# Cross attention in a fused two-block kernel: the last fold in other PSUM banks, the last turn behind the projection's first unit, two weight splits moved

## The chip, the cores and the metric

The kernel runs on one core of one Trainium2 chip. Its time is the device time of one execution in microseconds (us). Beside it stands one execution recorded by the hardware profiler; all times of instructions come from that one, counted from the start of its span.

## What is computed

The reference is two transformer-like blocks in float32 over 1024 tokens of width 1024. The first block mixes by retention and a state-space branch, then attends to 256 memory rows, then normalizes; the second block has four mixers and a feed-forward part. What the change touches is the cross attention at the end of the first block:

```python
qa = (h2 @ xa_wq[l]).reshape(B, L, XA_HEADS, XA_DH)      # 4 heads of 256
ka = (m @ xa_wk[l]).reshape(B, M, XA_HEADS, XA_DH)       # M = 256
va = (m @ xa_wv[l]).reshape(B, M, XA_HEADS, XA_DH)
s = jnp.einsum('blhd,bmhd->bhlm', qa, ka) * XA_DH ** -0.5
p = jax.nn.softmax(s, axis=-1)
o = jnp.einsum('bhlm,bmhd->blhd', p, va).reshape(B, L, XA_HEADS * XA_DH)
x = x + o @ xa_wo[l]
...
x = first_block(x, mem, ...); return second_block(x, ...)
```

## The kernel before

Every large product is made of three passes of float32r matmuls: an operand is split into a high part (a rounded copy) and a low part (what is left), and hi x hi, hi x lo and lo x hi are added up in PSUM. A weight arrives in halves in RAW; POOL writes the high part W_HI, and either POOL or DVE writes the low part W_LO (`dve_low_part`, L416: a split below). PSUM has 8 banks of 512 float32 columns per partition.

The cross attention folds the values into the output projection. For each head, and each half of the projection's 1024 columns, va (256 memory rows) is multiplied by that head's 256 rows of xa_wo, in 12 matmuls. That makes 8 folds (0 to 7). Their results replace those rows of W_HI and W_LO, so that the projection `xo` multiplies the attention's shares by folded weights. Folds 0 to 3 make up the first column block of `xo`, folds 4 to 7 the second.

The tokens are worked in 8 tiles of 128 rows (TT = 8). Each tile t has its chain over the engines, and fold n = t goes beside it:

- `scores(t)` on TensorE (PE, L1962): 16 matmuls into banks 0 and 1 for an even tile, 2 and 3 for an odd one; needs the query tile QTL and, from tile 2 on, that the exponentials of tile t - 2 are done (xa_e).
- `greatest(t)` on VectorE (DVE): the maximum over the memory rows (L2029) and its negative multiple (L2031).
- `probabilities(t)` on ScalarE (ACT): four exponentials with their sums, from the scores' banks into PM (L2006).
- `shares(t)` on DVE: the reciprocal of the sums (L2036) and the product into PM (L2037).
- `values(t)` on PE (L1976): fold t into banks 6 and 7. From the second on it waits for xw_lo(t), that DVE has read the fold before out of these banks.
- `folded_hi(t)` on ACT (L2013) and `folded_lo(t)` on DVE (L2043): the fold's high and low parts into W_HI and W_LO.
- `turn(t)` on PE (L1985): eight transposes of the shares into banks 4 and 5, after xa_p (shares) and xa_lo(t) (the turn before has been read).
- ACT's OP_HI (L2021) and DVE's OP_LO (L2055) take the turned shares as the projection's operand.

Each engine has its own fixed order, written out in `pe_attention`, `act_attention` and `dve_attention`. PE: scores 0, scores 1, then for each t values, turn, scores t + 2. ACT: probabilities t + 1, folded_hi t, OP_HI t. DVE: shares t + 1, folded_lo t, OP_LO t, greatest t + 2. Two splits of the second half of xa_wo (the weights that folds 4 to 7 need) are mixed into DVE's order by `together`. It takes several step lists, each yielding the time (in units) of its next step, and always runs the earliest. With `yield t` between shares t + 1 and folded_lo t, and the splits' times 0.5 and 1.5, the splits lie between shares 2 and folded_lo 1, and between shares 3 and folded_lo 2:

```python
together(dve_attention(dve, chain), dve_split_later(dve, "xo", (0.5, 1.5), skip=2))
dve.wait_ge(*x_in(48))
```

After the attention PE runs `xo` (`pe_gemm_steps`, matmuls at L518): 16 units, 8 token tiles for each of two column blocks, 24 matmuls each, in banks 0, 1, 2, 3, 0 and so on. A unit waits until its bank is free, its tile's operand is written (xa_lo) and, at the first unit of a column block, until that block's folds are written (xw_lo 4 and 8). DVE adds each unit to X (L580), which frees the bank. X shares its place in SBUF with the attention's buffers, so SP (the DMA queue) loads it again only after the last OP_LO (`sp.wait_ge(*xa_lo(TT))`, L3812), and DVE's adds wait for it (x_in). Then come a norm in place, the next norm and the second block's products, all in PE's order of units.

Of the kernel before, what the change touches and what calls it, by code (L numbers as in the profile page):

```python
# [133 lines left out]
def build(nc, I, out):  # L134
# [1804 lines left out]
    def dve_memory_values(dve):  # L1939
        g = gemms["xv"]  # L1940
        for n, (b, a, _, width) in enumerate(g.units):
# [3 lines left out]
            nc.vector.tensor_tensor(VL2[k // 4][:, k % 4, :], PS[:, unit_bank[g.first + n], 0:width],  # L1945
                                    VH[:, k, :].bitcast(F32), ALU.subtract).then_inc(*bank_dve.by(1))

    def xw_slot(n):

        return (gemms["xo"].first_block + n // XH) % 2, slice(2 * (n % XH), 2 * (n % XH) + 2)  # L1950

    def pe_attention(pe):
        T = nc.tensor
        g = gemms["xv"]

        def scores(t):
            pe.wait_ge(*xa_q[t % 2](16 * (t // 2 + 1)))
            if t >= 2:
                pe.wait_ge(*xa_e(4 * (t - 1)))
            for h in range(XH):  # L1960
                for k in range(2):
                    ins = T.matmul(PS[:, 2 * (t % 2) + h // 2, (h % 2) * MEM:(h % 2 + 1) * MEM],  # L1962
                                   QTL[:, t % 2, 2 * h + k, :], KA[:, 2 * h + k, :], start=k == 0, stop=k == 1)
            ins.then_inc(*xa_s.by(1))

        def values(n):
            slot, ks = xw_slot(n)
            pe.wait_ge(*w_split(2 * (gemms["xo"].first_block + n // XH) + n % XH // 2 + 1))
            if n:
                pe.wait_ge(*xw_lo(n))  # L1970
            for m in range(2):
                cols = slice(m * P, (m + 1) * P)
                for i in range(3):
                    for k in range(ks.start, ks.stop):
                        v = VL2[k // 4][:, k % 4, cols] if i == 2 else VH[:, k, cols]
                        ins = T.matmul(PS[:, 6 + m, :], v, (W_LO if i == 1 else W_HI)[:, slot, k, :],  # L1976
                                       start=i == 0 and k == ks.start, stop=i == 2 and k == ks.stop - 1)
            ins.then_inc(*xw_mm.by(1))

        def turn(t):  # L1980
            pe.wait_ge(*xa_p(t + 1))
            if t:
                pe.wait_ge(*xa_lo(t))
            for c in range(8):
                ins = T.transpose(PS_T(4)[:, c, :], PM[:, t % 2, c // 2, (c % 2) * P:(c % 2 + 1) * P], ident)  # L1985
            ins.then_inc(*xa_t.by(1))

        pe.wait_ge(*bank_act(gemms["xk"].free1_act))
        pe.wait_ge(*bank_dve(g.free0_dve + 6))
        scores(0)  # L1990
        pe.wait_ge(*bank_dve(g.free1_dve))
        scores(1)
        for t in range(TT):
            values(t)
            turn(t)
            if t + 2 < TT:
                scores(t + 2)

    def act_attention(act):

        def probabilities(t):
            act.wait_ge(*xa_nm(t + 1))
            if t >= 2:
                act.wait_ge(*xa_t(t - 1))
            for h in range(XH):
                act.activation(PM[:, t % 2, h, :], PS[:, 2 * (t % 2) + h // 2, (h % 2) * MEM:(h % 2 + 1) * MEM],  # L2006
                               ACT.Exp, bias=XST[:, t % 2, 1, h:h + 1], scale=SCALE,
                               accum_out=XST[:, t % 2, 2, h:h + 1]).then_inc(*xa_e.by(1))

        def folded_hi(n):  # L2010
            slot, ks = xw_slot(n)
            act.wait_ge(*xw_mm(n + 1))
            act.activation(W_HI[:, slot, ks, :], PS[:, 6:8, :], ACT.Copy).then_inc(*xw_hi.by(1))  # L2013

        probabilities(0)
        for t in range(TT):
            if t + 1 < TT:
                probabilities(t + 1)
            folded_hi(t)
            act.wait_ge(*xa_t(t + 1))  # L2020
            act.activation(OP_HI[:, :, t * P:(t + 1) * P], PS_T(4), ACT.Copy).then_inc(*xa_hi.by(1))  # L2021

    def dve_attention(dve, chain):
        V = nc.vector

        def greatest(t):
            st_ = XST[:, t % 2]
            dve.wait_ge(*xa_s(t + 1))
            chain(V.tensor_reduce(st_[:, 0, :], PS[:, 2 * (t % 2):2 * (t % 2) + 2, :]  # L2029
                                  .rearrange("p b (h m) -> p (b h) m", h=2), AX.X, ALU.max))  # L2030
            V.tensor_scalar(st_[:, 1, :], st_[:, 0, :], -SCALE, None, ALU.mult).then_inc(*xa_nm.by(1))  # L2031

        def shares(t):
            st_ = XST[:, t % 2]
            dve.wait_ge(*xa_e(4 * (t + 1)))
            chain(V.reciprocal(st_[:, 3, :], st_[:, 2, :]))  # L2036
            V.tensor_tensor(PM[:, t % 2], PM[:, t % 2], st_[:, 3, :].unsqueeze(2).to_broadcast([P, XH, MEM]),  # L2037
                            ALU.mult).then_inc(*xa_p.by(1))

        def folded_lo(n):  # L2040
            slot, ks = xw_slot(n)
            dve.wait_ge(*xw_hi(n + 1))
            V.tensor_tensor(W_LO[:, slot, ks, :], PS[:, 6:8, :], W_HI[:, slot, ks, :].bitcast(F32), ALU.subtract)\  # L2043
             .then_inc(*xw_lo.by(1))

        greatest(0)
        greatest(1)
        shares(0)
        for t in range(TT):
            if t + 1 < TT:  # L2050
                shares(t + 1)
            yield t
            folded_lo(t)
            dve.wait_ge(*xa_hi(t + 1))
            V.tensor_tensor(OP_LO[:, :, t * P:(t + 1) * P], PS_T(4), OP_HI[:, :, t * P:(t + 1) * P].bitcast(F32),  # L2055
                            ALU.subtract).then_inc(*xa_lo.by(1))
            if t + 2 < TT:
                greatest(t + 2)
        yield TT


    inplace = sem("inplace")
# [1717 lines left out]
    with nc.Block() as block:  # L3780
# [95 lines left out]
        def _(dve):  # L3876
# [11 lines left out]
                     dve_norm_tiles(dve, 2, chain, TT), dve_memory(dve, chain),  # L3888
                     dve_split_later(dve, "xk", (24.6, 25.15, 32.6, 33.0)), dve_split_later(dve, "xv", (34.9, 35.3, 36.95, 37.35)),
                     paced(dve_memory_values(dve), XV_START, XK_UNIT), dve_split_later(dve, "xo", (39.3, 39.8)))  # L3890
            together(dve_attention(dve, chain), dve_split_later(dve, "xo", (0.5, 1.5), skip=2))
            dve.wait_ge(*x_in(48))
            together(dve_gemm_add_steps(dve, "xo"), dve_norm_inplace_tiles(dve, 3, chain, TT),
                     dve_norm_tiles(dve, 4, chain, TT + 2), dve_split_later(dve, "pch", (22.4, 22.9)))
# [11 lines left out]
        @block.tensor  # L3906
        def _(pe):
            together(pe_norm1(pe), one_after_other(
                pe_gemm_steps(pe, "u", operand=(op_lo_done, turned_base(1)), first_hi=op_hi_done), 2 * TT, one_after_other(
                    pe_gemm_steps(pe, "qk"), 2 * TT, pe_gemm_steps(pe, "v"))),  # L3910
                     later(TABLES, pe_s5_tables(pe)), later(2 * TT + TABLES, pe_s5_in(pe)))
            pe.wait_ge(*consts_in(32))
            pe_gemm(pe, "gret")
            together(pe_gemm_steps(pe, "gs5"), pe_s5_y(pe))
            together(one_after_other(pe_gemm_steps(pe, "glu", ready=[(la_lo, KT - 1)], last_tile=la_lo(KT),
                                                   second_half=la_lo(2 * KT)), 2 * TT,
                                     pe_gemm_steps(pe, "out_s5", operand=(la_lo, 2 * KT))), pe_retention(pe))
            together(one_after_other(pe_gemm_steps(pe, "out_ret", operand=(r_lo, 0), banks=[(r_g, TT)]), 2 * TT,
                                     pe_gemm_steps(pe, "xq", operand=(op_lo_done, turned_base(2)))),
                     pe_norm_tiles(pe, 2, TT), pe_memory(pe),  # L3920
                     paced(pe_gemm_steps(pe, "xk", banks=[(op_lo_done, turned_base(0) + MEM // P)]), XK_START, XK_UNIT),
                     paced(pe_gemm_steps(pe, "xv"), XV_START, XK_UNIT))
            pe_attention(pe)
            together(one_after_other(pe_gemm_steps(pe, "xo", ready=[(xa_e, 4 * TT)], operand=(xa_lo, 0), folded=xw_lo), 2 * TT,
                                     pe_gemm_steps(pe, "pa", operand=(op_lo_done, turned_base(4)))),
                     pe_norm_tiles(pe, 4, TT + 2))
            together(pe_gemm_steps(pe, "pch"), pe_sgu(pe))
            together(pe_gemm_steps(pe, "ptok", passes_from=2 * TT), pe_conv(pe), pe_delta_gates(pe), pe_gla_gates(pe),
                     pe_delta_decay_first(pe), pe_delta_prepare(pe, 0, (20, 20.6, 21.2, 21.8, 22.4)))
            pe.wait_ge(*bank_act(gemms["ptok"].free1_act))  # L3930
            together(pe_delta_head(pe), pe_delta_next(pe), pe_delta_tail(pe), pe_gla(pe))
            together(pe_gemm_steps(pe, "out2", operand=out2_operand, banks=[(dn["u"], 2 * NPAIR)], low_apart=True), pe_ffn(pe), pe_norm5(pe),
                     pe_last_tail(pe), pe_last_gla(pe))
# [29 lines left out]
```

## Time and profile before

| | us |
|---|---|
| time, median of 3 runs (2456.63, 2457.57, 2464.69) | 2457.57 |
| the profiled execution's own time | 2458.69 |
| its span | 2456.8 |
| PE busy (matmul) | 2375.2 (97%) |
| DVE busy | 1451.3 (59%) |
| ACT busy | 679.2 (28%) |
| POOL busy | 193.3 (8%) |

A line of a time line has the start, the duration, the engine, the line in the kernel, the operation with what it writes and reads, and the count of instructions merged into it. In brackets stands how long the engine was idle before, and what ended that. Instructions of one engine overlap a little: the next may start before the end of the one ahead is recorded. PE's ends are modelled. The granted clock is TensorE's, as a share of full speed (1.00 is 2.4 GHz, 0.50 is 1.2 GHz).

### The profile page before, as it was taken

Reading aid. Unit: us, or ns where it says so; the run is one execution under the profiler, and the core shown is the slowest. Engines: PE = TensorE matmul, PEld = TensorE weight load, DVE = VectorE, ACT = ScalarE, POOL = GpSimd, SP = SyncE. Lnnn points to the kernel's source line nnn. Section 1 sums busy time; section 2 is a strip of 40 time slices with the busy share of each in tenths; the row PEclk is TensorE's granted clock in tenths of the full one; section 3 lists DMA queues with packets and bytes.
Section 4 is the critical chain, followed back from the end, with each engine's and each line's share of the span. In section 5 each row is a group of like instructions: output and inputs, shape, how many; then the busy total and the mean of one; then the engine's idle time right before and its main releaser. Section 6 shows DMA issues by size and latency. Waiting matters only on the chain.

```text
span 2456.8 us, 35223 instructions
## 1 busy us (share of the span) xinstructions
PE 2375.2 (97%) x14746; PEld 1979.8 (81%) x14746; DVE 1451.3 (59%) x2462; ACT 679.2 (28%) x1096; POOL 193.3 (8%) x89
## 2 busy tenths in 40 slices
PE   7999999999999999999999999889999999999998
PEld 5887888887878788978887887777888888888887
DVE  5785259928886241461622552765566657777777
ACT  4211122124221021140423335441244432122123
POOL 1000000000000240201100000001000000000000
PEclk9999999999999999999999999999999999999999
DMA  7345652255576515432052352222155556434442
GB/s 232 124 142 177 208 177 104 90 185 180 169 235 213 197 56 214 134 111 86 35 201 79 132 182 65 74 76 104 43 172 188 180 200 218 139 136 137 134 145 91
DMA packets 269201, 354.30 MB, mean 144 GB/s; under 512 B 34961, under 2 KB 159858, under 8 KB 269042
## 3 DMA queue, kind: packets, MB, share of 16 engines
q1 hardware_dynamic: 236066, 301.56, 37.0%
q10 hardware_dynamic: 32976, 50.48, 5.5%
q8 instruction: 117, 1.92, 0.3%
q14 instruction: 42, 0.34, 0.0%
HBM read 244.93 MB, written 107.05 MB: 143 GB/s over the span
## 4 chain that ended last, share of the span: by engine, by line
PE 77%; DVE 11%; DMA 4%; ACT 3%; issue 3%; SPq 1%; ACTq 0%; DVEq 0%
PE PS L518 24%; PE PS L521 17%; PE PS L3369 16%; PE PS L3449 9%; DVE W_LO L416 1%; PE PS L697 1%; DMA LAR<-ret_d 1%; PE PS L2579 1%; DMA x_d<-X 1%; PE PS L1319 1%; PE PS L1182 1%; PE PS L2574 1%; PE PS L1315 1%; DVE T L982 1%; DMA CB<-pch_d 1%
## 5 line engine op out<-in xcount | busy, mean ns | idle before, releaser
L518 PE MATMUL PS<-W_HI,OP_HI 128*128 128x512 f32 (+1 forms) x1152 | 292.6, 396 | 3.2 <-DVE XO L1507 3.2
L518 PE MATMUL PS<-W_LO,OP_HI 128*128 128x512 f32 (+1 forms) x1152 | 279.1, 384 | 1.3 <-DVE W_LO L416 1.3
L518 PE MATMUL PS<-W_HI,OP_LO 128*128 128x512 f32 (+1 forms) x1152 | 279.0, 384 | 0.0
L451 POOL TENSOR_SCALAR W_HI<-RAW 128x2048 fp32r<-128x2048 f32 (+1 forms) x66 | 132.8, 2024 | 1531.1 <-PE PS L518 680.5
L518 PEld LDWEIGHTS PS<-W_LO,OP_HI 128*128 128x128 f32 x1152 | 212.6, 188 | 45.1 <-DVE W_LO L416 1.7
L518 PEld LDWEIGHTS PS<-W_HI,OP_LO 128*128 128x128 f32 x1152 | 212.6, 188 | 42.7 <-issue 0.5
L518 PEld LDWEIGHTS PS<-W_HI,OP_HI 128*128 128x128 f32 x1152 | 208.9, 191 | 46.7 <-issue 3.6
L547 ACT ACTIVATE OST<-PS 128x512 f32<-128x512 f32 (+2 forms) x152 | 85.8, 564 | 439.6 <-PE PS L521 240.2
L416 DVE TENSOR_TENSOR W_LO<-RAW,W_HI 128x2048 fp32r<-128x2048 f32 (+1 forms) x58 | 139.0, 2413 | 81.0 <-POOL W_HI L451 61.7
L521 PE MATMUL PS<-OP_HI,W_HI 128*128 128x512 f32 x704 | 179.1, 396 | 0.0
L521 PE MATMUL PS<-OP_HI,W_LO 128*128 128x512 f32 x704 | 174.2, 389 | 0.0
L521 PE MATMUL PS<-OP_LO,W_HI 128*128 128x512 f32 x704 | 174.1, 389 | 0.0
L521 PEld LDWEIGHTS PS<-OP_HI,W_LO 128*128 128x128 f32 x704 | 132.2, 188 | 27.9
L521 PEld LDWEIGHTS PS<-OP_LO,W_HI 128*128 128x128 f32 x704 | 132.1, 188 | 27.4
L521 PEld LDWEIGHTS PS<-OP_HI,W_HI 128*128 128x128 f32 x704 | 129.1, 188 | 27.2 <-issue 0.7
L3599 DVE TENSOR_TENSOR X<-X,PS 128x512 f32<-128x512 f32 x176 | 114.5, 682 | 16.0 <-PE PS L3449 14.8
L580 DVE TENSOR_TENSOR X<-X,PS 128x512 f32<-128x512 f32 x48 | 32.7, 685 | 130.8 <-PE PS L518 117.8
L3449 PE MATMUL PS<-WD_HI,A_HI 128*128 128x512 f32 x352 | 108.4, 389 | 0.0
L3449 PE MATMUL PS<-WD_HI,A_LO 128*128 128x512 f32 x352 | 108.4, 389 | 0.0
L3449 PE MATMUL PS<-WD_LO,A_HI 128*128 128x512 f32 x352 | 108.3, 389 | 0.0
L3576 DVE TENSOR_TENSOR WRL<-RAW,WRH 128x1024 fp32r<-128x1024 f32 x77 | 93.1, 1221 | 16.7 <-ACT WRH L3461 16.7
L3461 ACT ACTIVATE WRH<-RAW 128x1024 fp32r<-128x1024 f32 x77 | 78.0, 1052 | 85.1 <-DVE RAW L3568 74.3
(529 smaller groups left out, 3734.1 us busy)
## 6 DMA issues: line engine op xcount, KB each, us to landing
RAW<-in_w_gate_up SPq DMA_DIRECT2D x88, 512.0 KB, 5.6
RAW<-in_w_in SPq DMA_DIRECT2D x28, 1024.0 KB, 6.2
RAW<-in_w_out SPq DMA_DIRECT2D x12, 1024.0 KB, 8.8
LE<-spill_d SPq DMA_DIRECT2D x22, 512.0 KB, 4.5
RAWD<-in_w_down SPq DMA_DIRECT2D x11, 1024.0 KB, 5.0
X<-x_d SPq DMA_DIRECT2D x4, 2048.0 KB, 8.9
x_d<-X SPq DMA_DIRECT2D x2, 4096.0 KB, 18.2
ptok_d<-OST ACTq DMA_DIRECT2D x24, 256.0 KB, 2.0
```

The source lines that it names most:

```text
L416: nc.vector.tensor_tensor(W_LO[:, b % 2, ks, 0:width], RAW[:, r % 2, :, 0:width], W_HI[:, b % 2, ks, 0:width].bitcast(F32), ALU.subtract). ...
L451: nc.gpsimd.tensor_scalar(hi, raw, 1.0, 1.0, ALU.mult, ALU.mult).then_inc(*w_hi.by(1))
L518: ins = nc.tensor.matmul(PS[:, bank, 0:width], act_part[:, k, a * P:(a + 1) * P], w_part[:, slot, k, 0:width], start=start, stop=stop)
L521: ins = nc.tensor.matmul(PS[:, bank, 0:width], w_part[:, slot, k, a * P:(a + 1) * P], act_part[:, k, h * HALF:h * HALF + width], start=sta ...
L547: act.activation(OST[:, s % 4, 0:lo], PS[:, unit_bank[g.first + n], 0:lo], func)\
L580: nc.vector.tensor_tensor(X[:, a, c:c + width], X[:, a, c:c + width], PS[:, unit_bank[g.first + n], 0:width], ALU.add).then_inc(*bank_dve. ...
L697: ins = nc.tensor.transpose(PS_T(turn_bank(n))[:, c, :], XN[:, t % 2, c * P:(c + 1) * P], ident)
L3369: ins = nc.tensor.matmul(PS[:, bank, :], w[:, r, k, f * P:(f + 1) * P], x[:, ks + k, ts], start=clear and n == 0 and k == 0, stop=n == 2 a ...
L3449: ins = nc.tensor.matmul(PS[:, 4 + v % 4, :], a[:, f, t * P:(t + 1) * P], w[:, f, c * HALF:(c + 1) * HALF], start=n == 0 and f == 0, stop= ...
L3461: act.activation(WRH[:, r], region_source(j, r), ACT.Copy).then_inc(*ff_hi.by(1))
L3576: V.tensor_tensor(WRL[:, r], region_source(j, r), WRH[:, r].bitcast(F32), SUB).then_inc(*ff_lo.by(1))
L3599: V.tensor_tensor(X[:, t, c * HALF:(c + 1) * HALF], X[:, t, c * HALF:(c + 1) * HALF], PS[:, 4 + v % 4, :], ADD).then_inc(*ff_x.by(1))
```

## The change

Three edits in the cross attention, and none elsewhere:

- Fold 7 is written to banks 2 and 3 (`xw_bank`), those of the last scores, and waits for the last exponential, `xa_e(4 * TT)`, instead of `xw_lo(7)`. Its readers `folded_hi` and `folded_lo` follow.
- `turn` becomes `turn_shares`. The last one, turn 7, leaves `pe_attention` and goes into a step list of its own beside `xo`: at 0.95, so between unit 0 and unit 1. At 1.95 the same list waits for `xw_lo(8)`, ahead of unit 2, which uses bank 2.
- `yield t` in `dve_attention` moves behind `greatest(t + 2)`, and the splits' times become 0.1 and 1.1: the two splits now lie between greatest 3 and shares 3, and between greatest 4 and shares 4.

```diff
--- before.py
+++ after.py
@@ -1945,6 +1945,10 @@
             nc.vector.tensor_tensor(VL2[k // 4][:, k % 4, :], PS[:, unit_bank[g.first + n], 0:width],
                                     VH[:, k, :].bitcast(F32), ALU.subtract).then_inc(*bank_dve.by(1))
 
+    def xw_bank(n):
+
+        return 6 if n < TT - 1 else 2
+
     def xw_slot(n):
 
         return (gemms["xo"].first_block + n // XH) % 2, slice(2 * (n % XH), 2 * (n % XH) + 2)
@@ -1966,24 +1970,18 @@
         def values(n):
             slot, ks = xw_slot(n)
             pe.wait_ge(*w_split(2 * (gemms["xo"].first_block + n // XH) + n % XH // 2 + 1))
-            if n:
+            if n == TT - 1:
+                pe.wait_ge(*xa_e(4 * TT))
+            elif n:
                 pe.wait_ge(*xw_lo(n))
             for m in range(2):
                 cols = slice(m * P, (m + 1) * P)
                 for i in range(3):
                     for k in range(ks.start, ks.stop):
                         v = VL2[k // 4][:, k % 4, cols] if i == 2 else VH[:, k, cols]
-                        ins = T.matmul(PS[:, 6 + m, :], v, (W_LO if i == 1 else W_HI)[:, slot, k, :],
+                        ins = T.matmul(PS[:, xw_bank(n) + m, :], v, (W_LO if i == 1 else W_HI)[:, slot, k, :],
                                        start=i == 0 and k == ks.start, stop=i == 2 and k == ks.stop - 1)
             ins.then_inc(*xw_mm.by(1))
-
-        def turn(t):
-            pe.wait_ge(*xa_p(t + 1))
-            if t:
-                pe.wait_ge(*xa_lo(t))
-            for c in range(8):
-                ins = T.transpose(PS_T(4)[:, c, :], PM[:, t % 2, c // 2, (c % 2) * P:(c % 2 + 1) * P], ident)
-            ins.then_inc(*xa_t.by(1))
 
         pe.wait_ge(*bank_act(gemms["xk"].free1_act))
         pe.wait_ge(*bank_dve(g.free0_dve + 6))
@@ -1992,9 +1990,24 @@
         scores(1)
         for t in range(TT):
             values(t)
-            turn(t)
+            if t + 1 < TT:
+                turn_shares(pe, t)
             if t + 2 < TT:
                 scores(t + 2)
+
+    def turn_shares(pe, t):
+        pe.wait_ge(*xa_p(t + 1))
+        if t:
+            pe.wait_ge(*xa_lo(t))
+        for c in range(8):
+            ins = nc.tensor.transpose(PS_T(4)[:, c, :], PM[:, t % 2, c // 2, (c % 2) * P:(c % 2 + 1) * P], ident)
+        ins.then_inc(*xa_t.by(1))
+
+    def pe_last_shares(pe):
+        yield 0.95
+        turn_shares(pe, TT - 1)
+        yield 1.95
+        pe.wait_ge(*xw_lo(TT))
 
     def act_attention(act):
 
@@ -2010,7 +2023,7 @@
         def folded_hi(n):
             slot, ks = xw_slot(n)
             act.wait_ge(*xw_mm(n + 1))
-            act.activation(W_HI[:, slot, ks, :], PS[:, 6:8, :], ACT.Copy).then_inc(*xw_hi.by(1))
+            act.activation(W_HI[:, slot, ks, :], PS[:, xw_bank(n):xw_bank(n) + 2, :], ACT.Copy).then_inc(*xw_hi.by(1))
 
         probabilities(0)
         for t in range(TT):
@@ -2040,7 +2053,7 @@
         def folded_lo(n):
             slot, ks = xw_slot(n)
             dve.wait_ge(*xw_hi(n + 1))
-            V.tensor_tensor(W_LO[:, slot, ks, :], PS[:, 6:8, :], W_HI[:, slot, ks, :].bitcast(F32), ALU.subtract)\
+            V.tensor_tensor(W_LO[:, slot, ks, :], PS[:, xw_bank(n):xw_bank(n) + 2, :], W_HI[:, slot, ks, :].bitcast(F32), ALU.subtract)\
              .then_inc(*xw_lo.by(1))
 
         greatest(0)
@@ -2049,14 +2062,13 @@
         for t in range(TT):
             if t + 1 < TT:
                 shares(t + 1)
-            yield t
             folded_lo(t)
             dve.wait_ge(*xa_hi(t + 1))
             V.tensor_tensor(OP_LO[:, :, t * P:(t + 1) * P], PS_T(4), OP_HI[:, :, t * P:(t + 1) * P].bitcast(F32),
                             ALU.subtract).then_inc(*xa_lo.by(1))
             if t + 2 < TT:
                 greatest(t + 2)
-        yield TT
+            yield t
 
 
     inplace = sem("inplace")
@@ -3888,7 +3900,7 @@
                      dve_norm_tiles(dve, 2, chain, TT), dve_memory(dve, chain),
                      dve_split_later(dve, "xk", (24.6, 25.15, 32.6, 33.0)), dve_split_later(dve, "xv", (34.9, 35.3, 36.95, 37.35)),
                      paced(dve_memory_values(dve), XV_START, XK_UNIT), dve_split_later(dve, "xo", (39.3, 39.8)))
-            together(dve_attention(dve, chain), dve_split_later(dve, "xo", (0.5, 1.5), skip=2))
+            together(dve_attention(dve, chain), dve_split_later(dve, "xo", (0.1, 1.1), skip=2))
             dve.wait_ge(*x_in(48))
             together(dve_gemm_add_steps(dve, "xo"), dve_norm_inplace_tiles(dve, 3, chain, TT),
                      dve_norm_tiles(dve, 4, chain, TT + 2), dve_split_later(dve, "pch", (22.4, 22.9)))
@@ -3923,7 +3935,7 @@
             pe_attention(pe)
             together(one_after_other(pe_gemm_steps(pe, "xo", ready=[(xa_e, 4 * TT)], operand=(xa_lo, 0), folded=xw_lo), 2 * TT,
                                      pe_gemm_steps(pe, "pa", operand=(op_lo_done, turned_base(4)))),
-                     pe_norm_tiles(pe, 4, TT + 2))
+                     pe_norm_tiles(pe, 4, TT + 2), pe_last_shares(pe))
             together(pe_gemm_steps(pe, "pch"), pe_sgu(pe))
             together(pe_gemm_steps(pe, "ptok", passes_from=2 * TT), pe_conv(pe), pe_delta_gates(pe), pe_gla_gates(pe),
                      pe_delta_decay_first(pe), pe_delta_prepare(pe, 0, (20, 20.6, 21.2, 21.8, 22.4)))
```

## Rows read from the trace of the kernel before

**Rows 1.** Page, part 4: the chain that ended last, by engine

```profile
PE 77%; DVE 11%; DMA 4%; ACT 3%; issue 3%; SPq 1%; ACTq 0%; DVEq 0%
```

**Rows 2.** Waits, 1040 to 1130 us: who waited for whom, us, times, longest

```profile
DVE XST L2036 <- ACT PM L2006: 12.6, 7, 2.0
...
PE PS L1976 <- DVE W_LO L2043: 6.2, 3, 3.0
```

**Rows 3.** Time line of DVE, 1065 to 1127 us

```profile
1065.06 2.29 DVE L416 TENSOR_TENSOR W_LO<-RAW,W_HI 128x2048 fp32r<-128x2048 f32 x1
...
1069.53 1.22 DVE L2029 TENSOR_REDUCE XST<-PS 128x4 f32<-128x1024 f32 x1
...
1073.16 1.22 DVE L2037 TENSOR_TENSOR PM<-PM,XST 128x1024 f32<-128x1024 f32 x1
1074.30 2.29 DVE L416 TENSOR_TENSOR W_LO<-RAW,W_HI 128x2048 fp32r<-128x2048 f32 x1
...
1078.77 1.22 DVE L2029 TENSOR_REDUCE XST<-PS 128x4 f32<-128x1024 f32 x1
...
1085.81 1.22 DVE L2029 TENSOR_REDUCE XST<-PS 128x4 f32<-128x1024 f32 x1
...
1099.88 1.22 DVE L2029 TENSOR_REDUCE XST<-PS 128x4 f32<-128x1024 f32 x1
...
1105.78 1.22 DVE L2055 TENSOR_TENSOR OP_LO<-PS,OP_HI 128x1024 fp32r<-128x1024 f32 x1
...
1126.71 1.88 DVE L580 TENSOR_TENSOR X<-X,PS 128x512 f32<-128x512 f32 x3 [12.91 <-DMA X<-x_d]
```

**Rows 4.** Time line of PE, 1063 to 1123 us

```profile
1063.72 3.62 PE L1962 MATMUL PS<-KA,QTL 128*128 128x256 f32 x16
...
1091.94 0.79 PE L1976 MATMUL PS<-W_HI,VH 128*128 128x512 f32 x2
...
1094.88 1.03 PE L1985 MATMUL PS<-CONST,PM 128*128 128x128 f32 x8
1095.75 3.62 PE L1962 MATMUL PS<-KA,QTL 128*128 128x256 f32 x16
1099.02 0.81 PE L1976 MATMUL PS<-W_HI,VH 128*128 128x512 f32 x2
...
1106.01 0.70 PE L1976 MATMUL PS<-W_HI,VH 128*128 128x512 f32 x2 [3.04 <-DVE W_LO L2043]
...
1110.14 1.34 PE L1985 MATMUL PS<-CONST,PM 128*128 128x128 f32 x8
1111.23 2.10 PE L518 MATMUL PS<-W_HI,OP_HI 128*128 128x512 f32 x8
...
1122.24 1.98 PE L518 MATMUL PS<-W_HI,OP_HI 128*128 128x512 f32 x8
```

**Rows 5.** Time line of ACT: the end of the last exponential

```profile
1103.05 0.21 ACT L2006 ACTIVATION_READ_ACCUMULATOR PM<-PS,XST 128x1 f32 x1
```

**Rows 6.** Windows: us, length, busy of PE, PEld, DVE, ACT, POOL, clock, DMA

```profile
1108.00:1110.00 2.00, 2.00 (x6) 1.54 (x5) 0.00 (x0) 0.00 (x0) 0.00 (x0) 0.50 0.00 0
```

**Rows 7.** Time line of SP's queue: the reload of X

```profile
1113.83 0.37 SPq L3813 DMA_DIRECT2D X<-x_d  x1
```

**Rows 8.** Windows, in the middle of the attention

```profile
1070.00:1080.00 10.00, 8.08 (x41) 6.66 (x40) 7.92 (x8) 3.76 (x10) 0.00 (x0) 1.00 0.22 68
```

**Rows 9.** Time line of PE: first and last of nine later waits over 1 us

```profile
1272.96 0.66 PE L2245 MATMUL PS<-CONST,WSL 128*128 128x128 f32 x4 [1.86 <-DMA BSC<-in_sgu_b_spatial]
...
1684.27 0.69 PE L2610 MATMUL PS<-SD,WTb 64*64 64x64 f32 x8 [2.41 <-DVE OP_LO L2398]
```

**Rows 10.** Windows, the two later stretches below full clock

```profile
1620.00:1630.00 10.00, 8.59 (x170) 7.91 (x169) 7.33 (x14) 2.29 (x4) 0.00 (x0) 0.83 0.01 2
1680.00:1690.00 10.00, 6.38 (x29) 5.08 (x30) 8.86 (x11) 2.00 (x5) 0.00 (x0) 0.83 0.83 296
```

**Rows 11.** Time line of DVE: a split while POOL works

```profile
1038.08 2.95 DVE L416 TENSOR_TENSOR W_LO<-RAW,W_HI 128x2048 fp32r<-128x2048 f32 x1
```

## The prediction

> **What bounds the kernel now.** I read the page first: the chain that ended last is TensorE (PE) for 77% of the span and VectorE (DVE) for 11% [rows 1]. So a change is worth what it takes out of PE's own time line, and only where PE waits. The table of waits, cut to the cross attention, comes next: PE's folds (L1976) waited three times for a W_LO that DVE had to write, 6.2 us in all and 3.0 us at the longest, and DVE itself stood seven times for 12.6 us in front of its reciprocals, waiting for ScalarE's (ACT's) exponentials [rows 2]. That second wait is a hole of 2.00 us in every tile of DVE's loop.
>
> Then DVE's time line. Its loop runs from one maximum (L2029) to the next. Where a weight split (L416) lies in it, a lap is 1078.77 - 1069.53 = 9.24 us; without one it is 1085.81 - 1078.77 = 7.04 us [rows 3]. The split is 2.29 us long and the next instruction starts 0.08 us before the recorded end of the one ahead (1073.16 + 1.22 = 1074.38 against 1074.30), so it takes 2.2 us of DVE's order: the whole difference. It sits *after* the shares and *ahead of* the folded low part, outside the 2.00 us hole.
>
> Last, PE's time line. Values, turn and scores of a tile without a wait take 1099.02 - 1091.94 = 7.08 us: 3.27 us for the scores (1095.75 to 1099.02), 3.81 us for values and turn together (1091.94 to 1095.75) [rows 4]. PE and DVE therefore both need about 7.05 us a tile, and the laps of 9.24 us are the two that DVE holds up. The last fold stands alone: no scores are left to fill PE, so it waits 3.04 us until 1106.01, and then takes 1110.14 - 1106.01 = 4.13 us.
>
> **Part 1: two splits behind the maximum.** No instruction is added; two of 2.2 us move. Up to the shares of tile 2 nothing differs. Then the split that started at 1065.06 is gone from there [rows 3], and the folded low part 1 takes its place, with its inputs long written. It and OP_LO take 1.14 us of DVE's order each (the OP_LO at 1105.78 shows 1.22, less the 0.08), so maximum 3 could start at 1067.34. It needs scores 3: 1063.72 + 3.62 = 1067.34 [rows 4], so 1067.4 instead of 1069.53. The split now follows that maximum, in the hole: 2.2 us of work for a hole of 2.00 us, of which the early start returns 0.08, so 0.1 to 0.2 us sticks out. The laps from maximum 3 to 4 and from 4 to 5 become 7.04 + 0.1 = 7.15 us, and maximum 5 comes at 1081.7 against 1085.81: DVE gains 4.1 us.
>
> PE cannot use all of it. From scores 3 (1063.72) on it no longer waits and needs 7.08 us a tile: scores 7 at 1063.72 + 4 x 7.08 = 1092.04, values 6 at 1095.31. Before it was 1099.02, so **3.7 us**. What is late next is PE itself, by some 0.4 us per tile against DVE. Who else waits for the moved splits: values 4 and 6, at about 1081 and 1095, for splits that end by 1071 and 1078. SP's next weight loads stand behind the query loads and come later still. POOL has nothing in this stretch. If the hole did not hide the splits, both would cost their 2.2 us again: 4.1 us, the whole gain.
>
> **Part 2: the last fold in banks 2 and 3.** Values 7 then wait for the last exponential in place of W_LO 6. Turn 6 ends 3.81 us after values 6 start, so PE is free at 1099.1. DVE's maximum 7 comes at 1081.7 + 2 x 7.04 = 1095.8, and in the profile the last exponential ends 1103.05 + 0.21 - 1099.88 = 3.38 us after that maximum starts [rows 3, 5]: 1099.2. PE starts about 0.15 us after its releaser (OP_LO 6 starts at 1105.78, so W_LO 6 ended at 1105.86; PE started at 1106.01), so values 7 start at 1099.3. Before: 1106.01, 6.7 us in all, of which 3.7 are part 1 and **3.0** this.
>
> With the wait goes the slow clock. From 1108 to 1110 the granted clock is 0.50, the 1.2 GHz level [rows 6], and the fold takes 4.13 us; fold 5 took 1094.88 - 1091.94 = 2.94 us and the turn after it 1095.75 - 1094.88 = 0.87 us. That is **1.2 us** more, and turn 7, 1111.23 - 1110.14 = 1.09 us, is **0.2 us** long. The Trainium skill (TensorE: Matmul & The Clock Gate, What's actually happening) has it that the throttled state is the default and that activity releases it; by that rule nothing is left here to bring the low level on, and the sum would hold these 1.4 us in full, as it does; were the low level to stay, it would be 6.8 us.
>
> **Part 3: turn 7 behind the output projection's first unit.** The turn still costs PE 0.87 us. What it saves is its wait: after values 7 end at 1102.2 it would stand until OP_LO 6 is written, 1105.78 + 1.22 - 4.1 = 1102.9, so with PE's 0.15 us some 0.8 us that never arise. Unit 0 needs tile 0's operand, folds 0 to 3, free bank 0 and the last exponential, all there: it starts at 1102.2. Queued behind the turn: ACT's OP_HI 7 and DVE's OP_LO 7, wanted only by unit 7, six units later. The new wait ahead of unit 2 (W_LO 7, since fold 7 lies in the banks of units 2 and 3) is met before 1106: ACT takes fold 7 right after OP_HI 6, and the like pair of copies behind turn 7 ended 3.7 us after that turn began [rows 7]. Unit 2 starts at 1114, unit 8, which needs all folds, later still.
>
> **Sum.** Units 0 and 1 take 1122.24 - 1111.23 = 11.01 us. After: 1102.2 + 11.0 + 0.87 = 1114.0 or 1114.1 for the start of unit 2, against 1122.24: **8.2 us**. In parts: 3.7 + 3.0 + 1.2 + 0.2, the rest rounding.
>
> **What must follow.** The reload of X stands on SP behind OP_LO 7, and that comes only after turn 7. Turn 7 started at 1110.14 and the load was issued at 1113.83 [rows 7], 3.7 us later, some 0.2 of it slow clock. Turn 7 now starts one unit, 5.5 us, after 1102.2, at 1107.7, so the load goes out at 1111.2, 2.6 us earlier where PE gains 8.2. It landed 1126.71 - 1113.83 = 12.9 us after its issue [rows 3, 7]: 1124.1, and the first add (1.88 / 3 = 0.63 us) frees bank 0 at 1124.7, PE seeing it 0.15 us later. Unit 4 wants that bank two units after unit 2, at 1125.0. The slack was 1122.24 + 11.0 - 1127.5 = 5.7 us and is now some 0.2 us. I take the load at its own duration and no stall, and keep 0 to 1 us for it. Behind unit 4 the chain is one unbroken run of PE, and weights, stores and norms are each released by work of that chain, so the shift should reach the end.
>
> The profiled execution took 2458.69 us (span 2456.8 and 1.9 around it): 2450.5. The median shown, 2457.57, lies 1.1 us below it, so I forecast **2449.4 us**.
>
> **Rivals.**
> *The clock falls elsewhere.* The two shorter waits of this stage, 3.2 us together [rows 2], left the clock at 1.00 (the second lies in [rows 8]); the one of 3.04 us did not. After the stage there are nine waits over 1 us, from 1272.96 to 1684.27 [rows 9], and low clock shows in only two stretches, 1620 to 1630 and 1680 to 1690 [rows 10], so most waits of that size go without it. Moving all of them by 8 us may add a spell or remove one, at 1.4 us each: 2450.8 to 2452.2 for one or two more, 2448.0 to 2446.6 for one or two fewer. Chances 0.12 and 0.10. A page's rule goes this way too: the Trainium skill (TensorE: Matmul & The Clock Gate, A second HAM failure mode: psum-queue depth-cycling) says that brief idling between groups that cycle through banks can make the clock oscillate. By it the denser tiles would bring such a spell into this stage, with the same price; the row at 1.00 speaks against it.
> *The moved splits run long beside the exponentials.* A split beside POOL took 2.95 us instead of 2.29 [rows 11]. With 0.66 us more in each lap, maximum 7 comes 1.3 us later, and the gain is 6.9: 2450.7. Against: POOL is idle here, and ACT is no such neighbour in any row. 0.08.
> *The load of X is the new bound.* If it took 3 us longer PE would stand at unit 4 for about 2.8 us: gain 5.4, 2452.2. Against: no other transfer is under way then. 0.06.
> *Slower than before.* Seven of the nine later waits bring no low clock now. At 1.4 us a spell, six new ones use up the 8.2 us, and all seven would give 2459.2, or more where a spell takes more of PE's time than here. It decides from the sixth on. 0.03.
> *It does not do what it says:* values 7 still stand for W_LO 6. That is then written 4.1 us earlier, and parts 1 and 3 alone give 4 to 5 us: 2453. Against: the wait is on the exponentials in the code, and banks 2 and 3 have no other reader. 0.03.
>
> **How the numbers follow.** The forecast has 0.58. 0.3% is 7.4 us, 2450.2, about what a measurement of this kernel can tell from no change. The forecast lies only 0.8 us beyond it, so I give a fifth of its chance to "within". Faster: 0.46 + 0.10 = 0.56. Slower 0.03. The rest, 0.41, within. The range takes in both clock cases, the long splits and the load: 2446.5 to 2452.5, leaving out the last two and the tails of the others.
>
> **What would show it.** In the profile after: laps of DVE about 7.1 us wherever a split lies, and a split that follows a maximum; a reciprocal that waits no more behind a split; no PE wait over 0.3 us from 1065 to the projection's end; values 7 at about 1099.3 and near 2.9 us long; granted clock 1.00 through the stage; unit 2 of the projection at about 1114.0; X issued at about 1111 with PE just reaching unit 4 as the first add ends. I am wrong if a wait or a slow spell appears at unit 4, if a split shows well over 2.3 us, or if the shift of 8.2 us shrinks on its way to the end.

## The result and the profile after

| | before | after |
|---|---|---|
| median of 20 runs, us | 2461.59 | 2451.51 |
| lowest to highest, us | 2455.19 to 2465.15 | 2445.50 to 2460.96 |
| profiled execution, us | 2458.69 | 2457.15 |
| its span and mean granted clock | 2456.8, 0.994 | 2455.3, 0.992 |

The ratio after to before is 0.9965 [0.9957, 0.9973]. Of 2461.59 us that is 8.6 us [6.6, 10.6] less; the sum said 8.2. The time that belongs to the ratio, 0.9965 x 2461.59 = 2453.0 us, is 3.6 us above the forecast and 0.5 above the upper end of the range: the gain was right and the time it was taken from was not. The miss is small: the median of after's own 20 runs, 2451.51, lies inside the range, and the interval of the ratio spans 4 us. The 20 runs of before include the three first shown, whose median was 2457.57.

The stage first. The page of the kernel after, part 4, the chain by engine, answers to [rows 1]; little moved:

```profile
PE 77%; DVE 10%; DMA 5%; ACT 3%; issue 3%; SPq 1%; ACTq 0%; DVEq 0%
```

The waits of after from 1040 to 1125 us (who waited for whom, us in total, times, longest) answer to [rows 2]. PE's wait for W_LO is no longer in the list, and DVE waits 8.7 us for the exponentials instead of 12.6, in five tiles instead of seven: the splits now fill two of the holes.

```profile
ACT PM L2019 <- DVE XST L2044: 25.0, 8, 3.6
DVE X L580 <- DMA X<-x_d: 12.9, 1, 12.9
DVE XST L2049 <- ACT PM L2019: 8.7, 5, 2.0
```

DVE's time line of after (start, duration, engine, line, operation) answers to [rows 3]:

```profile
1066.54 1.22 DVE L2042 TENSOR_REDUCE XST<-PS 128x4 f32<-128x1024 f32 x1
1067.80 0.17 DVE L2044 TENSOR_SCALAR XST<-XST 128x4 f32<-128x4 f32 x1
1067.88 2.28 DVE L416 TENSOR_TENSOR W_LO<-RAW,W_HI 128x2048 fp32r<-128x2048 f32 x1
1070.08 0.17 DVE L2049 RECIPROCAL XST<-XST 128x4 f32<-128x4 f32 x1
...
1073.69 1.21 DVE L2042 TENSOR_REDUCE XST<-PS 128x4 f32<-128x1024 f32 x1
...
1075.01 2.29 DVE L416 TENSOR_TENSOR W_LO<-RAW,W_HI 128x2048 fp32r<-128x2048 f32 x1
...
1080.83 1.22 DVE L2042 TENSOR_REDUCE XST<-PS 128x4 f32<-128x1024 f32 x1
...
1122.97 2.48 DVE L580 TENSOR_TENSOR X<-X,PS 128x512 f32<-128x512 f32 x4 [12.90 <-DMA X<-x_d]
```

A split follows its maximum, and the reciprocal starts right behind it without a wait. The laps with a split are 1073.69 - 1066.54 = 7.15 us and 1080.83 - 1073.69 = 7.14 us; the working said 7.15.

PE's time line of after answers to [rows 4]:

```profile
1062.88 3.62 PE L1966 MATMUL PS<-KA,QTL 128*128 128x256 f32 x16
...
1098.44 0.70 PE L1982 MATMUL PS<-W_HI,VH 128*128 128x512 f32 x2
...
1101.27 1.98 PE L518 MATMUL PS<-W_HI,OP_HI 128*128 128x512 f32 x8
...
1106.71 1.03 PE L2003 MATMUL PS<-CONST,PM 128*128 128x128 f32 x8
1107.50 2.07 PE L518 MATMUL PS<-W_HI,OP_HI 128*128 128x512 f32 x8
...
1113.04 1.98 PE L518 MATMUL PS<-W_HI,OP_HI 128*128 128x512 f32 x8
...
1123.92 2.00 PE L518 MATMUL PS<-W_HI,OP_HI 128*128 128x512 f32 x8
```

From 1062 us on no row of PE in the stage has a wait over 0.3 us. The last fold starts at 1098.44 and takes 1101.27 - 1098.44 = 2.83 us. Turn 7 stands between units 0 and 1. This trace runs 0.84 us ahead of the one of before when scores 3 start (1062.88 against 1063.72), so a **stage measure** is better than clock times: from the start of scores 3 to the start of unit 2. It was 1122.24 - 1063.72 = 58.52 us and is 1113.04 - 1062.88 = 50.16 us: 8.36 us less. The window over the stage (columns as in [rows 6]) shows PE busy for 62.94 of 63.00 us, at full clock:

```profile
1062.00:1125.00 63.00, 62.94 (x310) 53.46 (x309) 37.26 (x42) 23.55 (x58) 0.00 (x0) 1.00 0.36 127
```

SP's queue in after, the reload of X, answers to [rows 7]:

```profile
1110.10 0.37 SPq L3825 DMA_DIRECT2D X<-x_d  x1
```

The first add starts 12.87 us later. It ends at 1122.97 + 0.62 (a quarter of 2.48), PE could start 0.15 us after, at 1123.74, and unit 4 starts at 1123.92: the slack is 0.2 us, as forecast.

The two profiled executions, though, differ by 1.5 us and not by 8.4. Followed along PE (start in after less start in before, us), the shift went like this:

| place in the program | shift | what lies ahead of it |
|---|---|---|
| scores 3 | -0.8 | |
| unit 2 | -9.2 | the changed stage |
| behind PE's wait for BSC, near 1264 | -7.5 | low clock, 1.6 us |
| near 1487 | -5.8 | not traced further |
| PE's wait for P, 1529 | -3.9 | a store that landed 2.0 us later |
| near 1549 | -2.5 | low clock, 1.4 us |
| near 1647 | -4.1 | the spell of before near 1622 is absent |
| end | -1.5 | not traced further |

Two of these places. PE behind its wait for BSC in after ([rows 9] has that wait in before, where the clock stayed at 1.00 from 1272 to 1276), with the window behind it:

```profile
1263.92 0.66 PE L2257 MATMUL PS<-CONST,WSL 128*128 128x128 f32 x4 [2.11 <-DMA BSC<-in_sgu_b_spatial]
1264.33 3.51 PE L521 MATMUL PS<-OP_HI,W_HI 128*128 128x512 f32 x8
```

```profile
1264.00:1268.00 4.00, 4.00 (x13) 3.26 (x14) 1.82 (x6) 2.60 (x4) 0.00 (x0) 0.58 0.47 137
```

And DVE in after, at the copy that waits for ScalarE's stores of ptok:

```profile
1527.80 0.43 DVE L2899 COPY ATa<-VT 128x512 f32<-128x512 f32 x1 [4.60 <-DMA ptok_d<-OST]
```

In before that wait was 2.46 us. So either the gain is given back by a rule (a denser stage, more low clock later), or these are differences between any two executions, and the runs had to tell which.

### The profile page after: what moved, and what is told of

Read it like the earlier page. It is cut to its first block, busy times and chain, and to the rows that moved or that the text cites. A ratio compares the mean times of both kernels' runs of the same rounds, so it can differ in the third digit from the quotient of the medians.

```text
span 2455.3 us, 35223 instructions
## 1 busy us (share of the span) xinstructions
PE 2377.6 (97%) x14746; PEld 1980.7 (81%) x14746; DVE 1449.8 (59%) x2462; ACT 679.2 (28%) x1096; POOL 192.3 (8%) x89
## 4 chain that ended last, share of the span: by engine, by line
PE 77%; DVE 10%; DMA 5%; ACT 3%; issue 3%; SPq 1%; ACTq 0%; DVEq 0%
PE PS L518 23%; PE PS L521 18%; PE PS L3381 14%; PE PS L3461 9%; DMA LAR<-ret_d 1%; PE PS L697 1%; DMA RAW<-in_w_gate_up 1%; PE PS L1966 1%; DVE W_LO L416 1%; PE PS L1982 1%; PE PS L2591 1%; DMA x_d<-X 1%; PE PS L1319 1%; PE PS L2586 1%; DMA CB<-pch_d 1%
```

## The experiments

The splits and the bank were each made alone first; the place of turn 7 was tried only together with the bank. Stage measures are from the profiled execution of each kernel.

**split_only**: the kernel before with nothing but the splits moved.

```diff
-            yield t
             folded_lo(t)
...
-        yield TT
+            yield t
...
-dve_split_later(dve, "xo", (0.5, 1.5), skip=2))
+dve_split_later(dve, "xo", (0.1, 1.1), skip=2))
```

> The kernel before with the third edit alone: both splits behind a maximum. Measure: from the start of scores 3 to the start of unit 2 of the output projection on TensorE, 58.5 us before and 50.2 us after. Theory (the hole behind the maximum takes the split): VectorE's laps with a split fall from 9.24 to about 7.15 us, fold 6 starts 3.7 us earlier and fold 7 about 4.1 us earlier, still behind a wait of nearly 3 us for W_LO 6; the measure is 54.4 us, and 53.2 if the clock holds through that wait. Rival (the split beside ScalarE's exponentials runs longer): laps of 7.8 us or more, and the measure 55.7 or more.

The stage took 52.77 us, the laps 7.15 us. PE's time line shows the last fold's wait still there, 2.66 us, but the fold begins 4.1 us earlier after scores 3 (38.15 us against 42.29) and, unlike in before, keeps the full clock:

```profile
1101.49 0.70 PE L1976 MATMUL PS<-W_HI,VH 128*128 128x512 f32 x2 [2.66 <-DVE W_LO L2043]
```

The splits are hidden in the exponentials' hole. The 52.77 us are 0.4 less than the 53.2 expected for a clock that holds. In other executions of this kernel the half clock may still follow the wait that is left; one profile does not show it. Ratio 0.9980 [0.9969, 0.9992].

**bank_only** (the last fold in banks 2 and 3, turn 7 and splits where they were) and **bank_turn** (the whole change with the splits put back):

```diff
# bank_only, against before
+    def xw_bank(n):
+        return 6 if n < TT - 1 else 2
...
+            if n == TT - 1:
+                pe.wait_ge(*xa_e(4 * TT))
# bank_turn, against after
+            yield t
             folded_lo(t)
...
-            yield t
+        yield TT
...
-dve_split_later(dve, "xo", (0.1, 1.1), skip=2))
+dve_split_later(dve, "xo", (0.5, 1.5), skip=2))
```

> The kernel before with the first edit alone: fold 7 in banks 2 and 3, turn 7 ahead of the projection, splits at their old place. Theory: fold 7 starts about 0.15 us after the last exponential, 2.6 us earlier than before, and runs at full clock; turn 7 then waits 0.8 to 0.9 us for OP_LO 6; the measure (scores 3 to unit 2) is 55.3 us against 58.5, and no stretch of low clock stands in the attention. Rival (the low clock does not come from the wait): fold 7 takes 4.1 us again and the measure is 56 to 57 us.

> The changed kernel with the splits back at their old place: the first two edits without the third. Theory: the measure (scores 3 to unit 2) is 54.4 us, so these two edits give 4.1 us and the third adds the other 4.2; the reload of X and the fourth unit of the projection still meet within 0.3 us, since both stand behind the same turn. Rival (the edits overlap, and the splits matter only while fold 7 waits): the measure is 51 to 52 us.

55.28 and 54.31 us, ratios 0.9984 [0.9973, 0.9996] and 0.9974 [0.9963, 0.9984]. With turn 7 in place PE's time line, here of bank_only, has the wait that the prediction said would arise (forecast 0.8 us):

```profile
1105.75 1.07 PE L2002 MATMUL PS<-CONST,PM 128*128 128x128 f32 x8 [0.75 <-DVE OP_LO L2065]
```

**split_bank**: after, with turn 7 back in place.

```diff
-            if t + 1 < TT:
-                turn_shares(pe, t)
+            turn_shares(pe, t)
...
-        yield 0.95
-        turn_shares(pe, TT - 1)
```

> The changed kernel with turn 7 back ahead of the projection: first and third edit without the second. Theory: fold 7 as in the changed kernel; turn 7 then waits 0.8 us for OP_LO 6, and the measure (start of scores 3 to start of unit 2) is 51.0 us against 50.2 in the changed kernel. Rival (turn 7 finds OP_LO 6 written, the second edit only reorders): 50.2 us.

51.18 us, the same wait of 0.75 us, ratio 0.9970 [0.9959, 0.9980]. So the turn is worth 51.18 - 50.16 = 1.0 us here and 55.28 - 54.31 = 1.0 us without the splits; the splits are worth 54.31 - 50.16 = 4.15 us: the parts add up in either order.

**turn_late**: after, with turn 7 behind unit 1 instead of unit 0, to move the reload of X by one unit.

```diff
-        yield 0.95
-        turn_shares(pe, TT - 1)
         yield 1.95
+        turn_shares(pe, TT - 1)
         pe.wait_ge(*xw_lo(TT))
```

> The changed kernel with turn 7 behind unit 1 of the projection instead of unit 0, one unit (5.4 us) later. Theory (the reload of X, 12.9 us behind turn 7's operands, meets unit 4 within 0.3 us already): X is issued 5.4 us later, and TensorE waits about 5.3 us ahead of unit 4 for the first add, with a stretch of low clock behind the wait; start of scores 3 to start of unit 5 is 5.3 us longer than in the changed kernel, 6.5 with the slow clock. Rival (the reload has room): no wait at unit 4, the same time as the changed kernel.

PE's time line at unit 4, and the window behind it:

```profile
1131.83 3.75 PE L518 MATMUL PS<-W_HI,OP_HI 128*128 128x512 f32 x8 [5.22 <-DVE X L580]
1135.38 2.90 PE L518 MATMUL PS<-W_LO,OP_HI 128*128 128x512 f32 x8
```

```profile
1133.00:1135.00 2.00, 2.00 (x7) 1.52 (x6) 0.48 (x1) 0.00 (x0) 0.00 (x0) 0.50 0.00 0
```

One unit later on the reload is 5.2 us of wait: unit 4 does stand at the edge. The half clock behind the wait cost 2.7 us (expected 1.2), and from scores 3 to unit 5 the kernel takes 74.51 us against 74.84 in the first profile of before. Ratio 1.0002 [0.9992, 1.0011]: nothing is left of the gain. The reload itself is a fixed size; from its issue to the first add it took 12.77 to 13.02 us in all 17 profiles of this study.

**both_in_one**: after, with both splits behind the same maximum.

```diff
-dve_split_later(dve, "xo", (0.1, 1.1), skip=2))
+dve_split_later(dve, "xo", (0.1, 0.11), skip=2))
```

> The changed kernel with both splits behind the same maximum (3). Theory (the hole behind a maximum is 2.0 us and holds one split of 2.2): that lap of VectorE is 9.35 us and the next 7.04; TensorE, which was 0.4 us behind VectorE, loses 1.7 us; the measure (scores 3 to unit 2) is 51.9 us against 50.2. Rival (VectorE has slack elsewhere that would take a split anywhere): 50.2 to 50.6 us.

52.26 us; that lap is 9.36 us and PE waits 1.39 us for it, and another 0.34 us ahead of the last fold. The loss is 52.26 - 50.16 = 2.1 us where 1.7 was expected: nearly all of the second split shows. The hole takes one split and no more. Ratio 0.9975 [0.9963, 0.9988].

**clock_kept**: before, with 12 matmuls into bank 0, whose result nobody reads, in the wait ahead of the last fold.

```diff
+            if n == TT - 1:
+                pe.wait_ge(*xa_e(4 * n))
+                for i in range(12):
+                    T.matmul(PS[:, 0, :], VH[:, 0, 0:P], W_HI[:, slot, 0, :], start=True, stop=True)
```

> The kernel before with 12 matmuls more, whose results nobody reads, in the time in which TensorE waits ahead of fold 7 (they need 2.7 us of the 3.0). Nothing waits less. Theory (the low clock is what the idle wait left behind): granted clock 1.00 throughout the attention, fold 7 takes 2.9 us instead of 4.1 and starts when it did; the measure is 57.1 us against 58.5. Rival (fold 7 is slow for another reason): 58.5 us or more.

56.82 us at full clock, ratio 0.9988 [0.9976, 0.9999]. That looked like the 1.4 us of slow clock given back by activity. The next runs took this reading away.

**same_before** and **same_after**, both kernels again, unchanged:

> The kernel before, unchanged, for a second profile and its spread. Theory (executions of one program differ by where low clock falls, and the forecast stood on an execution with little of it): the median is near 2461.6 us and not 2457.6, the spread 10 us or more; the granted clock falls in an execution's time at 2.0 to 2.5 us for each 0.001; from scores 3 to unit 2 of the projection the second profile shows 58.5 us again, within 0.3. Rival (the three runs shown at first stood for the kernel): a median of 2457 to 2459 us.

> The changed kernel, unchanged, on the chip of the run beside it. Theory: the measure (scores 3 to unit 2) is 50.2 us again within 0.3, and the ratio to the kernel before 0.9955 to 0.9975, whatever this one profile's span is. Rival (8 us of the attention are given back later as a rule, as in the first profile): ratio 0.998 or more.

After repeats: 50.23 us, ratio 0.9966 [0.9954, 0.9977]. Before does not: its median here is 2459.29 us, between what the theory and the rival expected, with 2460.55 for the runs of before beside it. Against itself its ratio is 0.9994 [0.9984, 1.0004], but its stage took 56.92 us, and not 58.5. PE's time line and a window of this execution show the same wait with the clock at 1.00 behind it:

```profile
1103.21 0.70 PE L1976 MATMUL PS<-W_HI,VH 128*128 128x512 f32 x2 [2.97 <-DVE W_LO L2043]
...
1106.02 1.04 PE L1985 MATMUL PS<-CONST,PM 128*128 128x128 f32 x8
```

```profile
1105.00:1107.00 2.00, 2.00 (x15) 1.75 (x14) 0.00 (x0) 0.78 (x1) 0.00 (x0) 1.00 0.00 0
```

**look_1 to look_4**: the kernel before, unchanged, one profiled execution each, to find how often the slow clock follows that wait.

> The kernel before, unchanged: a third profile. Theory (a wait of 3.0 us is followed by low clock in some executions only): from scores 3 to unit 2 of the projection either 58.5 us with fold 7 over 4 us long, or 56.9 us with fold 7 at 2.8 us, the wait being 3.0 us in both. Rival (the slow fold belongs to the kernel, and the second profile was an exception): 58.5 us in all four looks.

> The kernel before, unchanged: a fourth profile. Theory and rival as for the third: 58.5 or 56.9 us from one execution to the next, against 58.5 in all.

> The kernel before, unchanged: a fifth profile. Theory and rival as for the third: 58.5 or 56.9 us from one execution to the next, against 58.5 in all.

> The kernel before, unchanged: a sixth profile. Theory and rival as for the third: 58.5 or 56.9 us from one execution to the next, against 58.5 in all.

The stage took 56.93, 59.68, 56.97 and 59.63 us, after waits of 2.98, 2.98, 3.00 and 2.97 us. PE's time line and a window of look_4:

```profile
1106.08 1.19 PE L1976 MATMUL PS<-W_HI,VH 128*128 128x512 f32 x2 [2.97 <-DVE W_LO L2043]
...
1111.33 1.32 PE L1985 MATMUL PS<-CONST,PM 128*128 128x128 f32 x8
```

```profile
1107.00:1109.00 2.00, 2.00 (x6) 1.54 (x5) 0.06 (x1) 0.00 (x0) 0.00 (x0) 0.50 0.00 0
```

Fold 7 takes 5.25 us there and 2.81 us in same_before. Over the six profiles of before, the half clock followed in three, at 58.52 - 56.92 = 1.6 us once and 2.7 us twice: 1.2 us in the mean, and a mean stage of 58.1 us. And clock_kept's 56.8 us is what before itself shows in the other three: it tells nothing of the dummy matmuls. Its ratio, 0.2 to 5.9 us less than before, does not decide either. What the runs do show is that without this wait no low clock came: in the eight profiles in which the last fold no longer waits for W_LO 6 (after, same_after, sgu_first, sgu_again, bank_only, bank_turn, split_bank, both_in_one) the clock is 1.00 throughout the stage.

**sgu_first** and **sgu_again** (the same kernel twice): after, with the small loads of the next stage put ahead of two weight loads on SP, so that PE's wait for BSC goes.

```diff
-        yield 0.2
+        yield -20
```

> The changed kernel with four small loads for the second block (WSL, LNW, LNB, BSC) put ahead of two weight loads in SP's queue. In the profile of the changed kernel TensorE waits 2.1 us for the last of them at 1264, and a stretch at half clock follows that the kernel before did not show after its wait of 1.9 us at 1273. Theory (later waits decide by their place whether low clock follows, and this is one): the wait is gone, no low clock follows, and the execution is 2.0 to 3.6 us shorter than the changed kernel. Rival (the wait moves to the weights or to the next load of that stage): the same time.

> The changed kernel with the four small loads ahead of two weight loads, once more, beside the changed kernel itself. Theory: TensorE's 2.1 us wait ahead of its use of WSL is gone again, and the ratio to the kernel before is 0.0008 to 0.0015 below that of the changed kernel. Rival (the wait comes back later or the gain drowns in the clock): the same ratio.

The wait is gone in both profiles; PE's time line of sgu_first:

```profile
1259.60 0.60 PE L2257 MATMUL PS<-CONST,WSL 128*128 128x128 f32 x4
```

Medians of six runs each are 2450.67 and 2448.50 us, ratios to before 0.9955 [0.9943, 0.9967] and 0.9958 [0.9947, 0.9970]. The mean of the 12 runs, 2450.2, is 2.0 us below the mean of the 28 runs of after, 2452.2, but the intervals of the ratios overlap with that of after: whether this version is ahead is open. The theory that a wait's place decides whether low clock follows does not hold. The wait for BSC, 1.7 to 2.5 us long, stands in the other 15 profiles, and low clock followed it in five of them: twice in before's six and once in after's two.

The stages and the runs beside each other. The first gain is 58.1 us (before, mean) less the stage, the second is what the ratio makes of 2461.6 us:

| kernel | stage, us | gain by the stage | gain by the ratio |
|---|---|---|---|
| bank_only | 55.28 | 2.8 | 3.9 [1.0, 6.6] |
| bank_turn | 54.31 | 3.8 | 6.4 [3.9, 9.1] |
| split_only | 52.77 | 5.3 | 4.9 [2.0, 7.6] |
| both_in_one | 52.26 | 5.8 | 6.2 [3.0, 9.1] |
| split_bank | 51.18 | 6.9 | 7.4 [4.9, 10.1] |
| after | 50.2 | 7.9 | 8.6 [6.6, 10.6] |

What the stage gains arrives at the end, as far as intervals of about 2 to 3 us to either side can tell: in every row it lies within the interval, or, for bank_turn, 0.1 us short of it. The give-back of the first profile was no rule.

**What the executions differ by.** 82 runs of before beside the experiments have a mean of 2461.7 us (2453.8 to 2469.2, standard deviation 3.3). Their time goes with the mean granted clock of the execution: correlation -0.77, 2.1 us for each 0.001; for the 28 runs of after -0.82 and 2.1 us. The low clock lies ahead of the stage as well as behind it, and comes back at the same places in a changing choice: near 1680 us in all 17 profiles, near 820 in 14, at before's last fold in three of six. Behind the stage the six profiles of before have two to five such stretches; the one that the prediction read had two. The wait for ptok's store is another such difference: it was 2.3 to 2.5 us in 9 of the 17 profiles and 4.0 to 4.6 in 8, and makes PE's wait for P 0.8 us or 2.2 to 2.7. In before it was three times each; in after it was long both times, and short in sgu_first, sgu_again, both_in_one and turn_late, which share the edits. What sets either was not tried.

## Why the prediction was right and wrong

- **Splits behind the maximum**: right. Laps of 7.15 and 7.14 us (7.15 forecast). Counted from scores 3, fold 6 starts 35.30 - 31.54 = 3.76 us earlier (3.7 forecast) and the last fold 42.29 - 35.56 = 6.73 us (6.7). As edits the shares differ: splits 4.1 to 4.2 us, bank 56.92 - 55.28 = 1.6 and turn 1.0, which at full clock make the same 56.92 - 50.16 = 6.76 us.
- **Last fold in banks 2 and 3**: right. It starts 0.14 us after the last exponential ends (1098.30), and no wait is left. Two small waits come where another edit is missing: 0.36 to 0.38 us ahead of the last fold with the splits at their old place (bank_only, bank_turn), and 0.75 us ahead of turn 7 with the turn there (bank_only, split_bank).
- **Turn 7 behind unit 0**: right; 1.0 us measured, of which 0.75 is the wait (0.8 forecast).
- **Unit 2 and the reload of X**: right. The measure was forecast as 58.52 - 8.2 = 50.3 and is 50.16 to 50.23 us; the slack at unit 4 is 0.2 us, and turn_late showed what stands behind that edge.
- **"the sum would hold these 1.4 us in full, as it does"**: wrong as a term of the sum. The slow clock behind the wait was read in one execution as a fixed part of before. It came in three of six, and cost 0, 1.6 or 2.7 us; its mean, 1.2 us, lies near the term only because that execution happened to have a spell of middling size. The rule that was weighed beside it (the Trainium skill, TensorE: Matmul & The Clock Gate, What's actually happening) agrees with the clock of 1.00 over the stage of after. In these runs the same wait brings the low level on in some executions and not in others; what decides it stays open.
- **"The median shown, 2457.57, lies 1.1 us below it, so I forecast 2449.4"**: this step failed. Three runs and a profiled execution at a mean clock of 0.994 were taken as the level of the kernel. Twenty runs have 2461.59 us, the 82 others 2461.7, at a mean clock of 0.9925. With that level the same 8.2 us give 2453.4, where 2453.0 was measured; as a ratio, 2449.4 / 2457.57 = 0.9967 was met by 0.9965. The step moved the forecast down by 1.1 us where the profiled execution was already 2.9 us below the level, and the range, built from one or two clock spells behind the stage, left no room for the level's own error, though the three runs shown were already 8.1 us apart.
- **The rivals**: the clock falling elsewhere was, in the first profile, the whole picture: 1.6 and 1.4 us of low clock behind the stage, and one spell of before absent. But same_after's ratio of 0.9966 and the table above show that it changes from execution to execution and does not answer the change. No low clock came into the changed stage in either profile of after. The rule weighed there (the Trainium skill, TensorE: Matmul & The Clock Gate, A second HAM failure mode: psum-queue depth-cycling) speaks of brief idling between groups of matmuls. The prediction turned it round: denser tiles idle less, and PE is busy for 62.94 of 63.00 us here, so the rule's condition is not met in after; no run here shows it. The other rivals did not come: the splits took 2.28 and 2.29 us, the load of X 12.87, the ratio's interval lies below 1, and the last fold no longer waits for W_LO 6.

## What to carry to other kernels

Put side work into the hole where an engine waits for another, measure the hole first, and put in no more than it holds: one split of 2.2 us fits the 2.00 us hole at 0.1 us a lap, two do not. Ahead of a step that is moved, look at the loads queued behind it: here one unit later cost 5.2 us of wait and 2.7 us of half clock. And when a forecast is given as a time, the base needs as much care as the sum: three runs that lie 8 us apart fix no level to the 1 or 2 us that a range may hang on, and a profiled execution with little low clock lies below it.

## What was not expected of the hardware

The same wait of 3.0 us of PE was followed by the half clock in three of six executions of one program, at a cost of 1.6 to 2.7 us, and by the full clock in the other three. Two executions of one kernel lie up to 15 us apart (2453.8 to 2469.2), and some 0.6 of the variance (0.77 squared) goes with the mean granted clock, at 2.1 us for each 0.001. The wait of 1.7 to 2.5 us for BSC was followed by it in five of 15 profiles. The reload of X kept its 12.77 to 13.02 us from issue to first add in every profile, while a small store kept DVE waiting either 2.3 to 2.5 or 4.0 to 4.6 us, and never between in 17 profiles.
